# Light expert pairs in 32-slot blocks on four column groups, three weight sets, an unrolled routed stage and an adding scatter

**Profile.** How to read it: one execution, slowest core, us unless ns; L and a number is a source line. 1 busy time by engine, 2 the same in 40 slices (tenths; PEclk the granted TensorE clock), 3 DMA queues, 4 the chain that set the end, 5 groups by cost and what they waited for, 6 DMA issues and landing times.

```text
span 930.4 us, 13928 instructions
## 1 busy us (share of the span) xinstructions
PE 860.4 (92%) x4436; PEld 470.1 (51%) x4437; DVE 268.6 (29%) x797; ACT 247.9 (27%) x484; POOL 88.4 (10%) x189
## 2 busy tenths in 40 slices
PE   7699999797898999999999999999999999999962
PEld 3199983534686744444444444444444444444521
DVE  2354426435226611111211121121212112121118
ACT  2353424134113312131222212121222213121231
POOL 3000011200022000101101010101101010100000
PEclk9889989798798999999999999999999999999977
DMA  8934447452526369099995999699996999999183
GB/s 326 362 133 160 182 181 276 151 181 92 222 81 263 103 272 376 40 366 415 428 425 245 406 427 426 271 371 420 427 425 254 397 427 426 426 427 426 77 302 157
DMA packets 55370, 273.84 MB, mean 294 GB/s; under 512 B 12720, under 2 KB 13056, under 8 KB 27312
## 3 DMA queue, kind: packets, MB, share of 16 engines
q1 hardware_dynamic: 42064, 258.23, 68.3%
q0 software_dynamic: 6560, 12.55, 3.6%
q10 hardware_dynamic: 6720, 2.70, 1.1%
HBM read 261.34 MB, written 22.07 MB: 305 GB/s over the span
## 4 chain that ended last, share of the span: by engine, by line
PE 85%; DVE 5%; DMA 4%; ACTq 2%; issue 2%; ACT 1%; SPq 0%; POOL 0%; POOLq 0%; DVEq 0%
PE psum L1174 27%; PE psum L1193 13%; PE psum L1150 10%; PE psum L870 8%; PE psum L1157 4%; PE psum L1071 4%; DMA expert_w<-in_w_exp_down 3%; PE psum L840 3%; PE psum L1099 2%; PE psum L1166 2%; PE psum L1089 1%; ACTq L480 1%; PE psum L1183 1%; PE psum L1226 1%; PE psum L825 1%
## 5 line engine op out<-in xcount | busy, mean ns | idle before, releaser
L1174 PE MATMUL psum<-expert_w,xg 128*64 128x512 f32 x1184 | 263.9, 598 | 3.4 <-DMA expert_w<-in_w_exp_down 1.7
L1174 PEld LDWEIGHTS psum<-expert_w,xg 128*64 128x64 f32 x1184 | 85.8, 137 | 150.1 <-issue 149.4
L1193 PE MATMUL psum<-expert_w,hidT 128*64 128x512 f32 x592 | 135.2, 599 | 0.0
L1150 PE MATMUL psum<-h2hl,sel 128*128 128x512 f32 x380 | 97.8, 403 | 0.5 <-ACT acc L616 0.5
L1150 PEld LDWEIGHTS psum<-h2hl,sel 128*128 128x128 f32 x380 | 68.4, 188 | 43.7 <-issue 30.0
L634 ACT ACTIVATE silg<-psum 128x256 f32<-128x256 f32 x37 | 14.2, 384 | 260.9 <-PE psum L1174 260.9
L1193 PEld LDWEIGHTS psum<-expert_w,hidT 128*64 128x64 f32 x592 | 39.3, 137 | 69.6 <-issue 69.6
L1597 DVE SCALAR_TENSOR_TENSOR hid<-psum,ws,silg 128x256 f32<-128x256 f32 x37 | 17.9, 483 | 195.7 <-ACT silg L634 195.7
L623 ACT COPY xs<-psum 128x512 f32<-128x512 f32 x76 | 44.5, 586 | 58.1 <-PE psum L1150 58.1
L1607 DVE COPY y_slot<-psum 128x512 f32<-128x512 f32 x37 | 25.6, 691 | 117.7 <-PE psum L1193 117.7
L1157 PE MATMUL psum<-ident,xs 128*128 128x128 f32 x304 | 47.7, 280 | 0.5 <-ACT xs L623 0.2
(11 more groups left out here) (370 smaller groups left out, 846.5 us busy)
## 6 DMA issues: line engine op xcount, KB each, us to landing
expert_w<-in_w_exp_gate SPq DMA_DIRECT2D x64, 1024.0 KB, 9.9
expert_w<-in_w_exp_up SPq DMA_DIRECT2D x64, 1024.0 KB, 11.9
expert_w<-in_w_exp_down SPq DMA_DIRECT2D x64, 1024.0 KB, 12.7
ring<-in_w_ada SPq DMA_DIRECT2D x24, 1024.0 KB, 7.0
pair<-in_w_in SPq DMA_DIRECT2D x6, 2048.0 KB, 9.6
y_rank<-y_d SPq DMA_DIRECT2D x8, 1024.0 KB, 12.9
pair<-in_w_out SPq DMA_DIRECT2D x2, 2048.0 KB, 8.2
x_tok<-in_x_prompt SPq DMA_DIRECT2D x2, 512.0 KB, 4.1
```

The lines of the kernel that those rows point to most:

```text
L1150: last = mm(bank[q][:, :], sel[:, t // 2, :, :], h2hl[:, t, 4 * q:4 * q + 4, :], start=t == 0, stop=t == 4)
L1174: last = mm(bank[3][CAP * x:CAP * x + CAP, :].rearrange("p (g n) -> p g n", g=2), xg[:, k, CAP * x:CAP * x + CAP], expert_w[2 * u + x][:, ...
L1193: last = mm(bank[4 + half][CAP * x:CAP * x + CAP, :], hidT[:, i, CAP * x:CAP * x + CAP], expert_w[2 * u + x][:, 2, o:o + 512], start=i == ...
```

**Old kernel.**

- time, median of 3: 931.21 us
- profiled execution, its own time: 932.22 us
- its span: 930.4 us
- TensorE busy: 860.4 us (92%)
- VectorE busy: 268.6 us (29%)
- ScalarE busy: 247.9 us (27%)
- DMA, mean over the span: 294 GB/s
- granted TensorE clock, mean: 0.952 of full speed

**Task.**

```python
def routed_experts(t, idx, wts, w_gate, w_up, w_down):   # t: 288 x 1024, idx, wts: 288 x 8
    # experts' rows sorted into blocks of one expert e
    def block(acc, xs):
        tok, w, e = xs
        xb = t[tok]
        yb = (jax.nn.silu(xb @ w_gate[e]) * (xb @ w_up[e])) @ w_down[e]   # 1024 -> 256 -> 1024
        return acc.at[tok].add((yb * w[:, None]).astype(acc.dtype)), None
...
x = x + gt2 * (routed + shared);   y = rms_norm(x, g_final)
```

**Modification.**

- Every second pair is "light": its blocks have 32 slots per expert instead of 64. In a light block gate and up run on four column groups (two experts times two halves of the inner dimension), and the two halves are added by ScalarE and VectorE; down runs on four column groups (two experts times two halves of the output columns).
- The order of the experts interleaves a pair from the less loaded half and one from the more loaded half.
- Three sets of weights instead of two.
- The loop over pairs is unrolled on all engines but the load queue, which loops over three pairs.
- The scatter adds into y_d, which is cleared in the front and has two rows per token (one per member of the pair); the eight-row read-back and the matmuls that add ranks are gone.
- In the front, small loads move from ScalarE's queue to GpSimd's, two of eight row copies go to VectorE, and the first w_in piece is loaded in two halves.

```diff
+LCAP = 32
+MAXL = -(-N // LCAP)
+SETS = 3
...
-    y_rank = [sb_at(f"y_rank{i}", [P, TOPK, D], F32, RING + 4 * TOPK * D * i) for i in range(3)]
+    y_sum2 = [sb_at(f"y_sum2_{i}", [P, 4, D], F32, RING + 4 * 8 * D * i) for i in range(3)]
...
-    y_d = nc.dram_tensor("y_d", [TOPK * N, D], F32, kind="Internal").ap()
+    y_d = nc.dram_tensor("y_d", [2 * N, D], F32, kind="Internal").ap()
+    y_halves = y_d.rearrange("r (h n) -> (r h) n", h=2)
...
+    def light(b):
+
+        return b % 2 == 0
...
     # the load queue
+        sp.wait_ge(s["gt2_out"], 32)
+        sp.wait_ge(s["fin_ok"], KC)
         sp.wait_ge(s["table_ok"], 1)
-        with sp.Fori(1, PAIRS // 2) as it:
...
+        for x in range(2):
+            expert(4 + x, expert_at(sp, 4 + x, E - 1), GATE_UP + DOWN)
+
+        def next_pair(b, u):
+
+            further, first = pair_blocks(sp, b - SETS)
+            done = sp.snap(first + further + 1)
+            ab = [expert_at(sp, b * 2 + x, E - 1) for x in range(2)]
+            sp.wait_ge(s["pgu_ps"], done)
+            for x in range(2):
+                expert(2 * u + x, ab[x], GATE_UP)
+            sp.wait_ge(s["yd_ps"], done)
+            for x in range(2):
+                expert(2 * u + x, ab[x], DOWN)
...
         sp.wait_ge(s["y_rows"], 1)
-        for q in range(TOPK):
-            sp.dma_start(y_rank[2][NS_ * (q % 4):NS_ * (q % 4) + NS_, q // 4, :], y_d[N * q + NP_:N * q + N]).then_inc(ranks_in(2, 0)[0], 16)
-        for i in range(2):
-            for q in (2, 3, 0, 1):
-                src = y_d.rearrange("(r t) d -> t r d", r=TOPK)[P * i:P * i + P, 2 * q:2 * q + 2, :]
-                sp.dma_start(y_rank[i][:, 2 * q:2 * q + 2, :], src).then_inc(ranks_in(i, q)[0], 16)
+        for i in (2, 0, 1):
+            src = y_d.rearrange("(x t) d -> t x d", x=2)[T0[i]:T0[i] + TN[i]]
+            sp.dma_start(y_sum2[i][0:TN[i], 0:2, :], src).then_inc(halves_in(i)[0], 16)
...
     # ScalarE, one block
+            if few:
+                act.copy(upper_k[:, :], bank[3][2 * LCAP:P, :]).then_inc(s["sl_ok"], 1)
+                act.wait_ge(s["hid_ok"], num(act, n * 3 + 1))
+                act.activation(silg[0:2 * LCAP, :], sums[:, 0:DE], ACT.Silu).then_inc(s["sl_ok"], 1)
...
     # GpSimd, one block
-            pool.indirect_dma_start(y_d[:, :], bass.IndirectOffsetOnAxis(ap=row[:, 0:1], axis=0), y_slot[:, :], None,
-                                    bounds_check=TOPK * N - 1, oob_is_err=False).then_inc(s["y_out"], 16)
+            if few:
+                pool.indirect_dma_start(y_halves, bass.IndirectOffsetOnAxis(ap=row[:, 0:1], axis=0), y_slot[:, 0:512], None,
+                                        bounds_check=4 * N - 1, oob_is_err=False, compute_op=ALU.add).then_inc(s["y_out"], 16)
+            else:
+                pool.indirect_dma_start(y_d[:, :], bass.IndirectOffsetOnAxis(ap=row[:, 0:1], axis=0), y_slot[:, :], None,
+                                        bounds_check=2 * N - 1, oob_is_err=False, compute_op=ALU.add).then_inc(s["y_out"], 16)
             pool.wait_ge(s["y_out"], gone_at)
...
     # TensorE, one block
+            if few:
+                for c in range(KC // 2):
+                    for q in range(2):
+                        for x in range(2):
+                            o, k = LCAP * (2 * q + x), 4 * q + c
+                            last = mm(bank[3][o:o + LCAP, :].rearrange("p (g n) -> p g n", g=2), xgL[:, c, q, LCAP * x:LCAP * x + LCAP],
+                                      expert_w[2 * u + x][:, 0:2, DE * k:DE * k + DE], start=c == 0, stop=c == KC // 2 - 1,
+                                      tile_position=(0, o))
...
+                for i in range(2):
+                    for half in range(2):
+                        for x in range(2):
+                            o, p = D * i + 512 * half, LCAP * (2 * half + x)
+                            last = mm(bank[4 + half][p:p + LCAP, :], hidT[:, i, LCAP * x:LCAP * x + LCAP],
+                                      expert_w[2 * u + x][:, 2, o:o + 512], start=i == 0, stop=i == 1, tile_position=(0, p))
...
-        with pe.Fori(0, PAIRS // 2) as it:
-            for u in range(2):
-                each_block(pe, it * 2 + u, lambda n, j, last: pe_block(u, n, it * 2 + u))
+        for b in range(PAIRS):
+            each_block(pe, b, lambda n, j, last: pe_block(b, n, light(b + 1) if last else light(b)))
...
     # VectorE, one block
+            if few:
+                dve.tensor_tensor(sums[:, 0:DE], bank[3][0:2 * LCAP, 0:DE], upper_k[:, 0:DE], ALU.add).then_inc(s["hid_ok"], 1)
+                dve.tensor_tensor(sums[:, DE:2 * DE], bank[3][0:2 * LCAP, DE:2 * DE], upper_k[:, DE:2 * DE], ALU.add).then_inc(s["hid_ok"], 1)
...
     # ScalarE to GpSimd, in the front
-                act.dma_start(dst, src).then_inc(s["small_in"], 16)
...
+                pool.dma_start(dst, src).then_inc(s["small_in"], 16)
```

More of the change, by code:

```diff
@@ L272, in layer @@
         loads[sl[0]] += 1
+        if n == KC:
+            loads[sl[1]] += 1
         turn.append(loads[sl[0]])
@@ L285, in piece @@
         return ring[slots_of[n][0]] if pieces[n][1] == 1 else pair[slots_of[n][0] // 2]
+    second_turn = 1 + sum(1 for n in range(FIRST_WIN) if slots_of[n][0] == slots_of[FIRST_WIN][1])
     SHARED = FRONT
@@ L346, in num @@
         return v if isinstance(v, int) else eng.snap(v)
+    def light(b):
+        return b % 2 == 0
     def pair_blocks(eng, b):
         b = num(eng, b)
-        further = eng.value_load(table[0:1, bass.ds(b, 1)], min_val=0, max_val=MAXB - 1)
-        first = eng.value_load(table[0:1, bass.ds(num(eng, b + PAIRS), 1)], min_val=0, max_val=PAIRS * MAXB - 1)
+        most = MAXB if isinstance(b, int) and not light(b) else MAXL
+        further = eng.value_load(table[0:1, bass.ds(b, 1)], min_val=0, max_val=most - 1)
+        first = eng.value_load(table[0:1, bass.ds(num(eng, b + PAIRS), 1)], min_val=0, max_val=PAIRS + N * TOPK // LCAP - 1)
         return further, first
@@ new lines, in next_pair @@
+        def next_pair(b, u):
[8 more added lines that the diff above has]
+                expert(2 * u + x, ab[x], DOWN)
+        with sp.Fori(1, PAIRS // SETS) as it:
+            for u in range(SETS):
+                next_pair(it * SETS + u, u)
@@ new lines, in _ @@
+        for b in range(PAIRS // SETS * SETS, PAIRS):
+            next_pair(b, b % SETS)
+        further, first = pair_blocks(sp, PAIRS // SETS * SETS - 1)
+        sp.wait_ge(s["yd_ps"], sp.snap(first + further + 1))
+        for g in range(2):
+            sp.dma_start(gt2B[:, g, :], gt2_d[g].partition_broadcast(P)).then_inc(s["tail_in"], 16)
+        sp.dma_start(g_finB[:, :], g_final.partition_broadcast(P)).then_inc(s["tail_in"], 16)
+        sp.wait_ge(s["y_rows"], 1)
+        for i in (2, 0, 1):
+            src = y_d.rearrange("(x t) d -> t x d", x=2)[T0[i]:T0[i] + TN[i]]
+            sp.dma_start(y_sum2[i][0:TN[i], 0:2, :], src).then_inc(halves_in(i)[0], 16)
@@ L489, in ada_rows @@
                 act.wait_ge(s["ada_T"], r)
-            for j in range(4):
+            for j in range(4 if r else 2):
                 act.copy(ada_row[32 * j:32 * j + 2, :], bank[b][32 * j:32 * j + 2, :]).then_inc(s["ada_row"], 1)
@@ L617, in _, with slots_in @@
         act.wait_ge(s["table_ok"], 1)
-        def slots_in(n):
+        def slots_in(n, few):
             for q in range(2):
                 act.wait_ge(s["xs_ps"], num(act, n * 2 + (q + 1)))
-                act.copy(xs[:, 4 * q:4 * q + 4, :], bank[q][:, :].rearrange("p (k n) -> p k n", k=4)).then_inc(s["xs_ok"], 1)
-        def gathered(n):
-            act.wait_ge(s["xg_ps"], num(act, n + 1))
-            for q in range(2):
-                last = act.copy(xg[:, 4 * q:4 * q + 4, :], bank[q][:, :].rearrange("p (k n) -> p k n", k=4))
+                if few:
+                    half = slice(2 * LCAP * q, 2 * LCAP * q + 2 * LCAP)
+                    last = act.copy(xs[half, 0:4, :], bank[q][half, :].rearrange("p (k n) -> p k n", k=4))
+                else:
+                    last = act.copy(xs[:, 4 * q:4 * q + 4, :], bank[q][:, :].rearrange("p (k n) -> p k n", k=4))
+                last.then_inc(s["xs_ok"], 1)
@@ L630, in gathered, with act_block @@
+        def gathered(n, few):
+            act.wait_ge(s["xg_ps"], num(act, n + 1))
+            if few:
+                last = act.copy(xgL[:, :, :, :], bank[1][:, :].rearrange("p (k q n) -> p k q n", k=4, q=2))
+            else:
+                for q in range(2):
+                    last = act.copy(xg[:, 4 * q:4 * q + 4, :], bank[q][:, :].rearrange("p (k n) -> p k n", k=4))
             last.then_inc(s["xg_ok"], 1)
-        def act_block(n):
+        def act_block(n, few, next_few):
             act.wait_ge(s["pgu_ps"], num(act, n + 1))
-            act.activation(silg[:, :], bank[3][:, 0:DE], ACT.Silu).then_inc(s["sl_ok"], 1)
-            slots_in(n + 1)
+            if few:
+                act.copy(upper_k[:, :], bank[3][2 * LCAP:P, :]).then_inc(s["sl_ok"], 1)
```

(170 more changed lines are left out.)

187 lines of the change are left out of this document (86 added, 101 removed).

**Predicted.** The prediction took the routed stage to be bound by both TensorE and DMA, with DMA limiting the gain. From 931 us it took off 45 for the stage, 20 for the tail and 3 for the front: 863 us, range 834 to 900.

**After the run.** The edit saved 4.7% of the run time.

The changed kernel takes 887.41 us, the median of 4 runs (885.59 to 889.24), against 931.84 us for the kernel before beside it (929.6 to 932.94). The ratio is 0.9526, with a 95% interval of 0.9493 to 0.9559: 44 us, or 4.7%, faster. The profiled execution has a span of 887.3 us.

The account below looks back on a forecast made before the run.

Parts of the forecast that it names:

- Light blocks: Routed stage: four column groups take gate and up from 7.09 to about 3.6 us, down 3.65 to 1.8; block 8.9 us.
- half the transposes: Light block on TensorE: having only half as many transposes saves 0.6 us.
- The count: Routed stage: the five further blocks stay with heavy pairs, giving 21 heavy and some 17 light blocks.
- The stage: Routed stage: DMA limits the gain; last weights land near 822 us, end near 837, about 45 us gained.
- The load queue: Routed stage: loads restart at 322 us; 61 experts, 192 MB at 427 GB/s, take 450 us.
- The scatter: Routed stage: adding must read as well as write its 9.4 MB, costing some 25 to 50 us more.
- The last block: End of the routed stage: the last heavy block ends some 15 us after the last weights land, near 837 us.
- Tail and front: Tail falls from 48 to 28 us, 20 gained; small DMA issues moved off ScalarE in the front give 3 us.
- The other way: Routed stage: adding scatter lands in 17 us, not 7.8; chained blocks take about 20 us, kernel about 1,110; slower 0.12.
- Stalls on fetching the unrolled code: Code without a loop may also stall on fetching; no size given; slower overall 0.12.
- The third set: Routed stage: a third set of weights lets loads restart at 322 instead of 336 us.

**Why the prediction was right in its direction and too high in its gain.**

The forecast was 863 us, from 834 to 900; 887.4 us was measured, inside the range and 24 us above the likeliest case.

**The main cause.** The kernel is 44 us faster because the tail lost its eight-row read-back and the matmuls that added it (19.6 us), and because the light blocks, with 32 slots per expert, took TensorE's bound off the routed stage: with every block at 64 slots and all else kept the kernel took 907.8 us, 20 more. TensorE also starts on the stage 3.8 us sooner. That some 70 us less TensorE work gave only about 20 us is because the DMA's time became the bound: from 405 to 831 us the DMA engines are busy without a break at about 400 GB/s, and TensorE waits 40 us for weights. With half of the bytes of each load the kernel took 839.5 us; with the scatter writing instead of adding it took 860.5 us. So the adding, which came with the change, costs about 26 us, more than the 19.6 us by which the whole tail became shorter.

**Light blocks.** The forecast said four column groups would overlap as two do, 7.09 to 3.6 us and 3.65 to 1.8 us. It was right: 3.64 and 1.92 us. It took another 0.6 us off for half the transposes and said 8.9 us a block; measured are 9.7. That step failed: the transposes in a block are those of the next block, so it is the heavy block that has fewer, and it spends most of the saving waiting for ScalarE's copy (0.44 us) and stays at 14.9 us. It cost little in the end, as TensorE was not the bound. The count was right: 21 heavy and 17 light blocks.

**The stage.** The forecast said that the DMA would not allow the full gain, that the last weights would land near 822 us and that the stage would end near 837. The mechanism was right and the size was off: the last gate and up weights landed at 841.5, and the end was at 859. This is the term that failed, 45 us of gain against 23.5. Over the 521 us from 321 us, where the loads of the third set begin, the trace gives the parts. The load queue took 460 us of the engines' time for 191.7 MB, 416 GB/s; the forecast took 450 us for 192 MB, at the 427 GB/s of the best slices. The scatter took 50 us, the upper end of the forecast's 25 to 50; its sum used this end without giving a reason, so the term came out right partly by luck. The loading of the unrolled code, which was left out, took 3 us. For the other 8 us the engines had nothing to do or were out of step, and the forecast had them full all the time: 321 + 460 + 50 + 3 + 8 = 842. They were busy 58% from 384 to 405 us, while the three blocks of one heavy pair held its set, and 57% from 831 to 841.7 us, at the very end. There TensorE waited for a load whose sixteen parts landed from 818.4 to 822.7 us (eight) and from 830.2 to 841.5 us (eight). In the kernel before, the parts of a load never landed more than 5.5 us apart. Why they drift apart stays open. The 1.6 MB of vectors for the tail were issued at 824.7 us, behind the last weights in the same queue, and are not counted as a cause of the delay.

**The last block.** 15 us were forecast from the last landing to the end; it was 17.2 from the start of the last gate and up. TensorE had stood idle for 6.9 us, waiting for these weights, and the granted clock shows what that cost (start:end, length, busy us of five engines from TensorE on, granted clock, DMA share, GB/s):

```profile
834.70:841.70 7.00, 0.13 (x2) 0.04 (x1) 2.43 (x10) 0.58 (x1) 1.92 (x3) 0.66 0.51 199
841.70:847.30 5.60, 5.54 (x14) 1.94 (x16) 0.00 (x0) 0.00 (x0) 0.00 (x0) 0.51 0.37 143
847.30:858.90 11.60, 11.16 (x53) 4.93 (x49) 1.40 (x4) 2.50 (x5) 0.18 (x1) 1.00 0.05 21
```

Half clock, 1.2 GHz, for the first 5.6 us, then the full 2.4 GHz: gate and up took 9.79 us instead of 7.09. In the Trainium skill, "TensorE: Matmul & The Clock Gate", section "What's actually happening", the default state is the throttled one and activity releases it; the trace agrees. Over the stage all 21 heavy blocks took 165.3 us, 16 more than at 7.09 each. The last one's 2.7 us surely count; of the others it is not shown, since there the weights were the bound.

**Tail and front.** 28 us of tail were forecast, and it is 28.4. Of the front 3 us were forecast and TensorE starts 3.8 us sooner. But the stage now ends when the DMA is done, and its loads begin at 320.9 us, where the forecast had 322: about 1 us of the 3 counts. So nearly the whole miss is the stage's end, 834 us with the front's 3 us taken off against 859: 10 us for the rate, 8 for engines that were not full, 3 for the code, 2 for the start and 2 for the last block.

**The other way.** The price for slower was an adding scatter that lands in 17 us instead of 7.8, each block waiting for the one before. It landed in 9.4 us in the median, 10.9 at most, and no matmul waited for it. With half the weight traffic and the adding left in, the kernel ran at TensorE's speed, and with the full traffic TensorE was busy 98% of the time from 400 to 500 us, so that chain did not bind. Stalls on fetching the unrolled code were not seen here either: of the idle time ahead of TensorE's matmuls from 325 to 850 us, 0.2 us is put down to "issue", time in which nothing that the profile shows was waited for. Where TensorE was the bound there was more of it in the stage, 4.5 us with every block at 64 slots and 5.5 us with half loads; whether that is code is not shown.

**The third set.** The forecast gave it only an earlier restart of the loads, some 14 us. With two sets the changed kernel took 915.2 us, 28 more: the DMA engines were busy 89% from 323 to 535 us instead of 97%, as loads start later and pairs with several blocks hold both sets. It was also slower than three sets with only 64-slot blocks, 907.8 us. How much of the light blocks' 20 us hangs on the third set is not shown, as two sets with only 64-slot blocks were not run.

**What to carry to other kernels.**

When two engines are both near full, speed up one and the gain ends at the other: add up the second bound's time in full, at the rate that its queue shows in its own busy time and not at the best slice, and leave some us for engines that stand idle or finish out of step. A scatter that adds is not priced as the write it replaces; here it took twice the DMA time for each byte, 27 us more for 9.5 MB, of which about 26 showed in the kernel's time. And a block made shorter may need deeper buffering of what it waits for: here, with two sets instead of three, the kernel took 28 us more.

**What the runs showed of the hardware.**

- An indirect DMA from on-chip memory moved 378 GB/s in its queue's busy time when it wrote (the kernel before, rows of 4 KB; 389 without the adding, rows of 2 and 4 KB), and 186 when it added. In the changed kernel GpSimd's instruction for it took 0.98 us when it wrote and 1.55 when it added, for 32-slot and 64-slot blocks alike; in the kernel before it took 1.12.
- Under a full stream of 1 MB loads such a scatter landed in 7.8 us in the median when it wrote and 9.4 when it added; the last adding one, when the stream was over, took 4.8 us. The Trainium skill, "DMA: Bandwidth & Descriptors", section "SWDGE vs HWDGE vs iDMA", says that the two kinds of queue feed different internal queues of an engine, which takes them in turn; the runs agree as far as they go: beside half the bytes of loads the adding scatter landed in 7.3 us.
- Four column groups with 512 moving columns each overlap about as well as two: 32 records in 3.64 us, against 7.09.
- After 400 us in which all sixteen DMA engines were busy without a break, the sixteen parts of one of the last 1 MB loads landed over 23.1 us, with the engines only 57% busy in the last 10.7 us before it was complete. In the kernel before, whose DMA had pauses, they never lay more than 5.5 us apart.
